# GpSimd issues each expert gather only when the gather three places ahead of it has landed

## The edit

Ahead of the issue of gather g, from g = 3 on, GpSimd waits until gather g - 3 has raised its buffer's semaphore on all 16 DMA engines. This holds for u and v gathers alike, and across the border between them. No other instruction changes.

```diff
     SPARE = [CAND, PICK_EQ]
+    IN_FLIGHT = 3
     unread = [over(f"unread{i}", [P, SPLIT * P], SPARE[i], U8) for i in range(2)]
...
                 if FREE_SLOTS <= g < ROW_SLOTS:
                     wait_used(pool, LAST_TILES + g - FREE_SLOTS)
+                if g >= IN_FLIGHT:
+                    wait_row(pool, g - IN_FLIGHT)
                 if g >= ROW_SLOTS:
                     last_of_u, last = pick_at(g - ROW_SLOTS)
                     pool.wait_ge(dotted if last_of_u else row_used, last + 1)
```

## The computation

```python
def peer_ffn(h, w_query, sub_keys, expert_u, expert_v):
    q = jnp.einsum('td,de->te', xt, w_query).reshape(T, PEER_HEADS, 2, PEER_KEY_DIM // 2)
    s = jnp.einsum('thcd,hcnd->thcn', q, sub_keys)
    sv, si = lax.top_k(s, PEER_TOPK)
    ...
    idx = jnp.take_along_axis(cand_idx, pos, axis=-1)      # 8 heads x 16 picks for each token
    g = jax.nn.softmax(top_s, axis=-1)
    def block(args):                                       # xb, ib, gb: tokens, picks, gates
        u = expert_u[ib]                                   # rows of 2048 floats
        a = gb * jax.nn.gelu(jnp.einsum('tkd,td->tk', u, xb), approximate=False)
        return jnp.einsum('tk,tkd->td', a, expert_v[ib])
```

## Baseline

| | us |
|---|---|
| median of 3 runs | 469.23 (468.25 to 492.62) |
| the profiled execution: time | 467.6 |
| the profiled execution: span of the slowest core | 465.8 |
| spans of all cores | 462.6 to 465.8 |
| busy: PE / DVE / ACT / POOL | 356.8 / 193.0 / 140.3 / 91.4 |
| DMA: 150.27 MB, mean | 323 GB/s |
| q1 (weights, from SyncE) / q0 (gathers, from GpSimd) | 87.17 MB / 62.31 MB |

### Its profile

How to read it: one execution, slowest core, us unless ns; L and a number is a source line. 1 busy time by engine, 2 the same in 40 slices (tenths; PEclk the granted TensorE clock), 3 DMA queues, 4 the chain that set the end, 5 groups by cost and what they waited for, 6 DMA issues and landing times. The chain is left out here.

```text
span 465.8 us, 7466 instructions; the slowest of 8 cores (462.6 to 465.8 us)
## 1 busy us (share of the span) xinstructions
PE 356.8 (77%) x3110; PEld 178.9 (38%) x3110; DVE 193.0 (41%) x449; ACT 140.3 (30%) x276; POOL 91.4 (20%) x79
## 2 busy tenths in 40 slices
PE   0899999899999999999657872056547695779954
PEld 0344437374667555442222330022212271225511
DVE  3400163413322111100202536979999959951003
ACT  1422212112121211220002400088978745543000
POOL 1000000000000000000000386088333313855100
PEclk9999999999999999978665575556865556799966
DMA  7999999999999999999999999999999999999991
GB/s 191 333 336 341 335 331 331 343 321 336 331 343 337 317 342 338 329 340 339 333 341 334 325 311 341 343 337 337 339 331 337 331 332 338 331 319 343 326 319 45
DMA packets 22148, 150.27 MB, mean 323 GB/s; under 512 B 3067, under 2 KB 3483, under 8 KB 4268
## 3 DMA queue, kind: packets, MB, share of 16 engines
q1 hardware_dynamic: 12384, 87.17, 56.1%
q0 software_dynamic: 9360, 62.31, 39.6%
q10 hardware_dynamic: 370, 0.30, 0.3%
HBM read 154.31 MB, written 0.26 MB: 332 GB/s over the span
## 5 line engine op out<-in xcount | busy, mean ns | idle before, releaser
L1107 DVE CUSTOM_DVE_ANT_0 rows<-rows,x_rep 128x2048 f32<-128x2048 f32 x32 | 73.1, 2289 | 16.2 <-DMA rows<-peer_u,pick_row 15.3
L1642 PE MATMUL bank<-same_row,laid_coefs 128*96 128x512 bf16 (+3 forms) x144 | 52.0, 503 | 35.9 <-DVE same_row L1208 33.5
L791 ACT ACTIVATE unread<-same_row 128x2048 uint8<-128x2048 bf16 (+15 forms) x48 | 65.8, 1370 | 32.6 <-DVE same_row L1208 30.6
L593 POOL DMA_INDIRECT rows<-peer_u,pick_row x32 | 44.3, 1385 | 60.5 <-DVE pick_row L1153 51.0
L589 POOL DMA_INDIRECT rows<-peer_v,value_row x31 | 41.1, 1324 | 55.7 <-DVE pre L1107 40.0
L1663 PE MATMUL bank<-rows,row_coef 128*32 128x256 f32 x512 | 41.3, 450 | 8.3 <-DMA rows<-peer_v,value_row 6.2
L1642 PEld LDWEIGHTS bank<-same_row,laid_coefs 128*96 128x96 bf16 x144 | 19.5, 158 | 69.0 <-issue 54.6
L564 POOL TENSOR_TENSOR rms<-rms,mhalf 128x4 f32<-128x4 f32 x1 | 1.0, 1016 | 181.8 <-DVE rms L1045 181.8
L1605 PE MATMUL bank<-ring,h1T 128*32 128x256 f32 x256 | 26.6, 547 | 11.8 <-DMA ring<-w_query 5.8
L1312 PE MATMUL bank<-ring,hT 128*128 128x512 f32 x64 | 31.6, 640 | 0.5 <-ACT hT L617 0.5
L1489 PE MATMUL bank<-probsT,h 128*128 128x512 f32 (+2 forms) x72 | 31.6, 565 | 0.0
(11 more groups left out here) (219 smaller groups left out, 390.4 us busy)
## 6 DMA issues: line engine op xcount, KB each, us to landing
ring<-w_q SPq DMA_DIRECT2D x16, 1024.0 KB, 31.3
ring<-w_v SPq DMA_DIRECT2D x16, 1024.0 KB, 31.1
ring<-w_out SPq DMA_DIRECT2D x16, 1024.0 KB, 17.0
ring<-w_query SPq DMA_DIRECT2D x16, 1024.0 KB, 31.1
ring<-w_k SPq DMA_DIRECT2D x12, 1024.0 KB, 32.7
ring<-w_k_rot SPq DMA_DIRECT2D x4, 1024.0 KB, 21.2
h<-x SPq DMA_DIRECT2D x4, 512.0 KB, 8.3
keysT<-keys_t SPq DMA_DIRECT2D x1, 1024.0 KB, 21.0
```

Source lines behind the costliest of these rows:

```text
L593: nc.gpsimd.indirect_dma_start(rows[g % ROW_SLOTS][:], None, peer_u, bass.IndirectOffsetOnAxis(pick_row[:, k:k + 1], 0)).then_inc(row_in[g ...
L791: nc.scalar.activation(unread[n % 2][:, 0:(last - first) * P], same_part(j, half, first, last).rearrange("p k q -> p (k q)"), ACT.Copy, ac ...
L1107: nc.vector.tensor_tensor_reduce(u_rows[:], u_rows[:], x_rep[:], 1.0, 0.0, ALU.mult, ALU.add, pre[:, k:k + 1]).then_inc(dotted, 1)
L1642: ins = nc.tensor.matmul(bank[g][0:PARTS * OWN, (lo - g * BUNCH) * P:], laid_coefs[j // BUNCH % len(laid_coefs)][:, j % BUNCH].rearrange(" ...
```

## Measured

Run time went up by 2.7%.

The kernel takes 481.2 us (479.64 to 484.86, 10 runs) against 468.86 us before (10 runs on the same chip): a ratio of 1.0269, interval 1.024 to 1.0298. It is 12.3 us, 2.7%, slower. Two of the ten runs before lie in a slower state of the chip (490.92 and 492.62 us); the ratio and its interval leave them out. The profiled execution took 479.15 us; its spans are 470.0 to 477.2 us, core 0 the slowest. Source lines are 3 higher than before.

A forecast was written before the change was run, and what follows sets the result against it. Transfers set the pace from the first gather at 262.95 us to the last landing near 455.9 us; 3 + 5 = 8 us lost less about 2 gives +6 us on 469.2 us, likeliest 475 us, range 467 to 500 us.

The forecast's parts named there:

- the size of the loss for a v gather: V gathers under the new wait: 0.1 to 0.2 us lost for each of 32, 5 us in the sum.
- about 2 us that fall behind other waits: Deduction from the 8 us lost over u and v gathers: about 2 us hidden behind other waits, leaving +6 us.
- The u term: U gathers under the new wait: 0.1 us lost for each of 29, 3 us in the sum.
- a comparison: At each issue: two gathers' 5.8 us of work outlast GpSimd's instruction plus DMA start and completion, 2.7 us, at worst 4.8.
- Unevenness: Margin lost at the wait: landed means on the slowest of 16 engines, and repeated v rows are skipped unevenly; no separate size.
- Free buffers: Free slots for gathers claimed no limit: the 9.66 us stall at 386.80 us lay ahead of the landing waited for.
- The strongest way to the other side: If 6.8 us of the first gather's 10.6 us is latency, the gathers lose 47 us in all: about 516 us.
- Its two prices: Losses if 6.8 us is latency: 1.0 us for each v gather and 0.5 us for each u gather.

## Looking back

### Why the forecast of no change beyond 2% was wrong

**What the wait removes.** The prediction said that the end is set by the transfers and that the time depends on whether two gathers in the queue outlast the way from a landing to the next data. That is the mechanism of the larger part: looking back four places cost 1.4 us, three places 12.3 us, two places 54.7 us, each against the kernel before on its own chip.

**The main cause** of the 12.3 us is that GpSimd's gather instructions are slow beside VectorE's long dots, 2.4 to 3.4 us in place of 1.0, when the queue holds only two more gathers. With dots of a quarter of the length and nothing else changed, the same wait cost 3.8 us (466.75 against 462.92 us): about 8.5 of the 12.3 us hang on the long dots.

**The step that failed** is the size of the loss for a v gather, and a deduction from it. The sum of the forecast took "0.1 to 0.2 us for each of 32 v gathers", 5 us, less "about 2 us that fall behind other waits", for which it gave no row. Measured from the landings of the DMA engines, a v gather lost 0.25 us, 8.1 us in all (6.6 us by the mean of the cores), and no saving behind other waits showed, as the transfers were the path from the first gather to the last; what the wait did give back came from the engines' ends (below). The u term, 0.1 us each, was right in size: 0.08 us, 2.5 us in all. Together they make 10.6 of the 12.3 us; another 0.7 us stand ahead of the first gather's landing, where the new wait has not acted yet, and are not its work. The forecast was +6 us, inside 2%; the result of 481.2 us lay inside the range, on the far side of 2%.

**Why the term was too small.** The term rested on a comparison: 5.8 us of work left in the engines, against 2.7 us from a landing to the next data, 4.8 us at worst. Three things were left out of it or taken as exceptions. First, the slow GpSimd instructions. The forecast took 1.0 us as the rule and 3.1 us as the worst, once in a while. From 370 to 410 us they took 1.67 us on average (25.11 us for 15 on core 0), and 2.4 to 2.7 us three times in a row, since each ended only 0.86 us behind a dot of 2.28 us on VectorE; in a row they also hold up each other, and the transfers fell from 333 to 290 GB/s. Second, the sum compared averages: it gave the engines 2 x 2.9 = 5.8 us of work, but the v gathers come every 2.7 us (86.5 us for 32), and the first engine is 2.3 us ahead of the last, so the first has about 2 x 2.7 - 2.3 = 3.1 us left when GpSimd is released, at best (an estimate from those rows). Third, GpSimd begins the next instruction 0.76 us after the last engine's landing (274.94 to 275.70 us at the first such wait of core 0), which was not in the sum.

**A loss and a gain that the forecast did not have.** On the average core the stretch from the first to the last gather's landing grew by 9.3 us. Engines that ran dry make 8.5 us of it. Packets that took longer, 399 ns for a row of 8 KB in place of 387, add 4.7 us. Against these stands a gain of 3.9 us: held together by the wait, the first and the last engine ended the last gather 3.0 us apart in place of 10.8 us.

**Unevenness was named as the first loss, and is the smaller one.** With the same 16 rows left out of every v gather, one for each engine, the engines of a v gather landed within 1.5 us of each other in place of 2.3, and the wait still cost 10.8 us.

**Free buffers** were rightly set aside: once the first gather is out, nearly all of GpSimd's waits in the trace after whose releaser is known are for landings (83 us on core 0, against 5.1 us for dots and 3.7 us for matmuls), and the 9.66 us stall for a dot did not come back.

**The strongest way to the other side** was told with the wrong number. It put up to 6.8 us of latency into a gather and 516 us into the result. Gathers landed as early as 5.9 us after issue, their transfer included, so that latency was not there; slower it was, by a quarter of what that way asked for (12.3 of 47 us). Its two prices do not fit each other either: 1.0 us for the instruction and 6.8 us of latency, less two gathers' work, spread over three gathers, give its 0.5 us for a u gather, but 0.7 us and not 1.0 us for a v gather of 2.9 us.

**What stays open.** With short dots the wait still cost 3.8 us. On the average core that is 4.1 us of engines that ran dry, put down to the way at its normal length and the distance between the engines together, which were not told apart; 4.0 us of longer packets (392 ns for a row in place of 384); and 4.0 us given back at the end. Why a packet gets longer under the wait was not found. Engines that run dry do not bring it about by themselves: with two places they ran dry for 50.8 us, and a row took only 387 ns against 384.

### What to carry to other kernels

A queue that looks needlessly deep can be what hides the uneven pace of its issuer. Before cutting it, compare the work left for the DMA engine that is furthest ahead, not the average, with the slowest issues in the busiest stage, not the median: here one more gather in flight, 2.7 to 3.1 us of work, made the difference between a loss of 12.3 us and one of 1.4 us. A GpSimd gather that runs beside long two-input VectorE instructions should be counted at up to their length plus its own: here 2.28 and 0.99 us, and 3.44 us was the longest.

### What the runs showed of the hardware

- A gather instruction on GpSimd that begins while a VectorE dot runs ends 0.80 to 0.87 us behind the dot's end (168 of 171 on the eight cores after the change), up to 3.4 us after it began. One that begins almost together with a dot can go either way: in the kernel before, 28 began up to 0.1 us behind a dot's start, of which 16 took 0.93 to 0.99 us and 12 took 3.0 to 3.1 us. With dots of 0.68 us none took longer than 1.65 us.
- A deep queue lets the sixteen DMA engines run 8.5 us apart on average in the v stage (4.2 us in the u stage), which costs time only at the end, 5.0 us of engines without a packet on the average core; a wait for the last engine three places back holds them to 2.3 us (1.5 us in the u stage). At the end of the last gather they were 10.8 us apart before and 3.0 us after. Half of the distance before comes from unevenly left-out rows: with even ones it was 4.0 us.
- The DMA share hides part of a loss: from 300 to 370 us it stayed at 0.99 while core 0 fell from 336 to 320 GB/s. Packets got longer. A row of 8 KB took 387 ns before and 399 ns after, all cores, on one chip. On the other two chips it took 384 ns without a wait; it took 388 ns with four places, 397 ns with three places and evenly left-out rows, 392 ns with three places and short dots, and 387 ns with two places. What makes the packets longer was not found.
